# Two-block transformer kernel on one core: meta rows first, a short first gather in layer one, and its closing norm by column halves

## The chip, the cores and the metric

The kernel runs on one core of a Trainium2 chip. The metric is the device time of one execution in microseconds (us), lower is better. Engines are named as the profile names them: PE (TensorE), DVE (VectorE), ACT (ScalarE), POOL (GpSimd), and SP, the sync engine, which here issues nearly all weight transfers.

## The reference, cut to what matters

Two transformer blocks over 256 tokens of width 1024, batch 1, all float32. Block one puts 16 learned meta rows ahead of the tokens and runs attention and a gated convolution; both blocks end in a mixture of 32 experts, of which each token takes two.

```python
h = jnp.concatenate([meta, x], axis=1)
mix = hybrid_mixer(rms_norm(h, pre_mix_norm[l]), ...)       # z = norm(h) @ w_in, attention, convolution, w_out
h = h + rms_norm(mix, post_mix_norm[l])
ffn = hier_moe(rms_norm(h, pre_ffn_norm[l]), ...)           # one group of 4, then 2 of its 8 experts; D_FF = 256
h = h + rms_norm(ffn, post_ffn_norm[l])                     # the norm at the end of layer one
# second block: differential attention and retention, w_out_2, then 32 experts of hidden size 512
routed = sum over the token's 2 experts of  weight * (silu(t @ w_gate[e]) * (t @ w_up[e])) @ w_down[e]
```

## The kernel before

Everything is written out by hand: each engine has its own instruction stream, and semaphores (`ev(name)`, `nth(name, n)`) order them. "Layer one" is the expert layer of block one (tag `m1`), "layer two" that of block two (`m2`).

**Weights.** They stream through `ring`, 12 slots of 1 MB (128 partitions x 2048 float32; `RING`, `CH`). SP issues the loads in the order of use; load number n waits until PE has counted `chunk_used` up to n - 11, so a load goes out when the slot 12 places earlier has been read. Layer one has 16 pairs of experts with six chunks each: two of gates, two of ups, two of downs. `FIRST_ORDER` puts the gates of pair n+1 ahead of the downs of pair n. The two gate chunks of pair 2 have homes of their own outside the ring (`m1_homes`). Before the first load of layer one that needs a freed slot (`place == base + RING`), SP issues the homes and the shared expert's up weights, waits for `gathered` to reach `KC` = 8, and issues the shared expert's down weights (L552).

**Routing and gather.** Each expert has 64 slots (`CAP`). The router's logits give `routed`; five small matmuls (`positions_of`) count places; DVE (`place`) turns them into a one-hot matrix `onehot` of 512 packed slots (`SLOTS`). The normed tokens are held as a high and a low part (`xs_high` by ACT, `xs_low` by DVE in `split_low`, L1959), and PE multiplies both with the one-hot (`gather`, L1274, 32 matmuls of 512 columns), which copies every slot's token exactly. ACT and DVE copy the result out of PSUM to `xgP`, and `bring` copies a pair's window of it to `xg2`. In layer two the kernel already works differently: `gather_fixed` (L1280, 32 matmuls of 256 columns) gathers only the slots of experts 0 to 3, from a small matrix `fixed`, and `gather_rest` packs all slots later.

**Pairs of layer one** (`first_layer` on each engine). `products(0, n)` are the gates of pair n, `products(1, n)` its ups (L1529, both experts' 64 slots side by side), `turn_hidden`, `turn_weights` (L1413, L1419) are transposes, `down` (L1439) the down products, `scatter` (L1459) adds a frame of two pairs to the sums in PSUM banks 0 to 3. `products(0, n)` reads two ring chunks and frees both at its end, and so do `products(1, n)` and `down`.

**Ends.** At the start, ACT squares each of two token tiles and the meta rows (`mean_square`), DVE scales them, PE transposes them (`turn_first_tokens`, L1972 and L1975), ACT and DVE copy them out as `xT`, and the products of `w_in` begin (L2564). At the end of layer one DVE multiplies the sums by the gain row (L2438), ACT squares them, and DVE adds the normed sum to `h` (L2444); then PE transposes `h` (L1992, `turn_tokens`) for block two's products (L2576).

Of the kernel before, what the change touches and what calls it, by code (L numbers as in the profile page):

```python
# [7 lines left out]
ALU = mybir.AluOpType  # L8
ACT = mybir.ActivationFunctionType
# [11 lines left out]
P = 128  # L21
# [100 lines left out]
def two_block_kernel(nc, t, out):  # L122
    ctx = ExitStack()
    with ctx:
        def sb(name, shape, dt=F32):
# [32 lines left out]
            "starts_shared": ("mixa", 3), "o2_gained": ("mixa", 4), "half_summed": ("gathered", 2 * KC + 1), "half_sq": ("fine_ms", 2),  # L158
            "fixed": ("zq_ready", 5), "m1_home_used": ("colsp", 1), "fixed_pe": ("colsp", 3), "fixed_vector": ("kr_turned", 3),
            "fixed_scalar": ("convG_ready", 4), "o4_scale": ("lag_ready", 1), "result0_right": ("lam_b", 1), "early0": ("x_in0", 48), "early1": ("x_in0", 48),  # L160
            "half_eps": ("fine_root", 2), "restored": ("fine_r", 1), "half_gained": ("h_ready", 6),
            "mixed1": ("h_ready", 0), "h_two": ("h_ready", 2), "mixed2": ("h_ready", 4),
        }

# [233 lines left out]
        GATHER_BANKS = {"m1": (6, 0, 1, 2, 3, 5, 6, 0), "m2": (0, 1, 2, 3, 0, 1, 2, 3)}  # L398
# [109 lines left out]
        def _(sp):  # L508
# [37 lines left out]
            def load_shared_rest():  # L546
# [3 lines left out]
                    .then_inc(ev("shared_up_in"), 16)  # L550
                sp.wait_ge(ev("gathered"), KC)
# [3 lines left out]
            def load_first_layer(cfg):  # L555

                for i, (pair, j) in enumerate(FIRST_ORDER):
# [86 lines left out]
            sp.dma_start(meta, t["meta_tokens"][:, :]).then_inc(ev("meta_in"), 16)  # L644
# [151 lines left out]
        def moe_scalar(act, cfg):  # L796
# [5 lines left out]
            def take_fixed(f):  # L802

                act.wait_ge(*nth("fixed_pe", f // 2 + 1))
# [50 lines left out]
            def first_layer():  # L855

                take_gates(0)
                act.wait_ge(*nth("starts_shared", 1))
                bring(1, 1, ev("xg"))
                for n in range(PAIRS):  # L860
                    take_turned_hidden(n)
                    if n + 1 < PAIRS:
                        take_gates(n + 1)
                    if n == SHARED_DOWN:
# [44 lines left out]
            def first_slots():  # L909

                take_gathered(1)
                take_gathered(3)
                act.wait_ge(ev("placed"), 5 * TURN[tag] - 1)
                second = window(1)
                for half in range(2):
                    act.wait_ge(ev("xgP_even"), 4 * turn + 2 * half + 2)
                    act.wait_ge(ev("xgP_odd"), 4 * turn + 2 * half + 2)
                    act.activation(xg2[:, 0, 4 * half:4 * half + 4, CAP:2 * CAP], xgP[:, 4 * half:4 * half + 4, second],
                                   ACT.Copy).then_inc(ev("xg"), 1)
# [2004 lines left out]
```

## Time and profile before

| | |
|---|---|
| median of 3 runs | 973.68 us (973.63 to 974.27) |
| profiled execution, its own time | 976.36 us |
| its span | 974.6 us, 1.76 us shorter |
| granted TensorE clock over the span | 0.986 |
| PE busy | 911.2 us, 93% |
| DMA | 339.86 MB, 349 GB/s on average |
| chain that ended last | PE 74%, DMA 16%, DVE 6%, ACT 2% |

A row of the timeline gives start, duration, engine, line, operation, what it writes and reads, the count of merged instructions, and in brackets the idle time just before with what ended it. PE has two records for each float32 matmul with float32 operands and one for each transpose and each matmul of the gathers. PE's ends are modelled, so its busy share does not tell how near it is to its peak.

### The profile page before, as it was taken

The page shows a single profiled execution, that of the slowest core. Times are in us where ns is not written, and L with a number is a line of the kernel's source. Part 1 is how long each engine was busy: PE and PEld are TensorE (multiplying, and loading weights), DVE is VectorE, ACT ScalarE, POOL GpSimd, SP SyncE. Part 2 cuts the span into 40 slices and gives each one's busy share as a digit, 9 for nine tenths or more (in the row PEclk, how much of TensorE's full clock was granted, in tenths as well). Part 3 has the DMA queues.
Part 4 walks back from the last instruction along what each step waited for, and adds up shares of the span by engine and source line. Part 5 has one row for each costly group of instructions (what it writes and reads, how often), then busy time and mean ns, then how long its engine had stood idle before and what let it go on. Part 6 is the DMA issues. An engine that isn't in the chain of part 4 may idle for free.

```text
span 974.6 us, 11515 instructions
## 1 busy us (share of the span) xinstructions
PE 911.2 (93%) x4589; PEld 483.8 (50%) x4589; DVE 270.4 (28%) x612; ACT 207.6 (21%) x443; POOL 23.3 (2%) x60
## 2 busy tenths in 40 slices
PE   7999999999899997999999999999998888899996
PEld 5777566555565555866557353333333333333332
DVE  3356158232111214132226142222111122201213
ACT  4233253222131214023333021111001111101112
POOL 4001200000000000000000000000000000000000
PEclk9999999999999999999998999999999999999998
DMA  9950466999999999745376999999999999999994
GB/s 314 391 190 1 179 247 223 422 421 422 420 421 420 422 421 387 265 151 173 133 296 254 409 392 424 427 427 426 428 427 427 429 430 428 429 427 424 421 419 184
DMA packets 55479, 339.86 MB, mean 349 GB/s; under 512 B 10014, under 2 KB 11186, under 8 KB 26243
## 3 DMA queue, kind: packets, MB, share of 16 engines
q1 hardware_dynamic: 49264, 337.07, 85.1%
q10 hardware_dynamic: 5746, 1.91, 0.8%
q8 instruction: 36, 0.59, 0.3%
q0 software_dynamic: 416, 0.16, 0.1%
q14 instruction: 17, 0.13, 0.0%
HBM read 338.07 MB, written 1.05 MB: 348 GB/s over the span
## 4 chain that ended last, share of the span: by engine, by line
PE 74%; DMA 16%; DVE 6%; ACT 2%; issue 1%; SPq 0%; DVEq 0%; ACTq 0%
PE ps L1375 16%; PE ps L1439 14%; PE ps L1529 9%; DMA ring<-in_expert_w_down_dram 9%; PE ps L2576 8%; PE ps L2725 5%; PE ps L2792 4%; PE ps L1459 3%; DMA ring<-in_w_gate_dram 2%; DMA ring<-in_w_up_dram 2%; DMA ring<-in_expert_w_up_dram 2%; PE ps L2564 1%; PE ps L1413 1%; PE ps L1274 1%; PE ps L1653 1%
## 5 line engine op out<-in xcount | busy, mean ns | idle before, releaser
L1375 PE MATMUL ps<-ring,work 128*64 128x512 f32 x1000 | 223.9, 598 | 9.2 <-DMA ring<-in_expert_w_up_dram 6.5
L1375 PEld LDWEIGHTS ps<-ring,work 128*64 128x64 f32 x1000 | 75.8, 137 | 144.8 <-issue 139.7
L1439 PE MATMUL ps<-ring,work 128*64 128x512 f32 x568 | 132.7, 609 | 9.5 <-ACT work L833 4.9
L1529 PE MATMUL ps<-ring,work 128*64 128x256 f32 x992 | 110.7, 380 | 4.5 <-DMA ring<-in_w_gate_dram 2.6
L1529 PEld LDWEIGHTS ps<-ring,work 128*64 128x64 f32 x992 | 73.8, 137 | 45.3 <-issue 15.2
L2576 PE MATMUL ps<-xT,ring 128*128 128x256 f32 (+1 forms) x384 | 85.7, 381 | 0.2 <-DVE xT L2000 0.2
L1439 PEld LDWEIGHTS ps<-ring,work 128*64 128x64 f32 x568 | 41.9, 139 | 83.5 <-issue 69.8
L2576 PEld LDWEIGHTS ps<-xT,ring 128*128 128x128 f32 x384 | 72.1, 190 | 11.3 <-issue 1.2
L833 ACT ACTIVATE work<-ps 128x256 f32<-128x256 f32 (+1 forms) x31 | 15.1, 487 | 292.3 <-PE ps L1413 292.3
L1042 DVE TENSOR_TENSOR work<-work,ps 128x512 f32<-128x512 f32 x14 | 9.6, 688 | 196.3 <-PE ps L1375 196.3
L1459 PE MATMUL ps<-parts 128*128 128x512 f32 x184 | 52.7, 415 | 5.3 <-DVE parts L1079 4.8
L2725 PE MATMUL ps<-ring,work 128*128 128x512 f32 x128 | 55.8, 593 | 0.4 <-issue 0.4
L1459 PEld LDWEIGHTS ps<-parts 128*128 128x128 f32 x184 | 31.7, 188 | 34.0 <-DVE parts L1079 14.9
L2792 PE MATMUL ps<-ring,xT 128*128 128x512 f32 x96 | 41.9, 592 | 0.0
L2725 PEld LDWEIGHTS ps<-ring,work 128*128 128x128 f32 x128 | 24.1, 190 | 29.8 <-issue 29.8
L821 ACT ACTIVATE work<-work 128x512 f32 x58 | 36.7, 636 | 6.5 <-DVE starts_i L1262 3.3
L839 ACT ACTIVATE work<-ps,small 128x512 f32<-128x512 f32 x14 | 9.6, 687 | 114.1 <-PE ps L1439 105.9
L1064 DVE TENSOR_SCALAR work<-ps,small 128x512 f32<-128x512 f32 x15 | 11.3, 750 | 75.8 <-PE ps L1439 69.4
L827 ACT ACTIVATE work<-ps 128x256 f32<-128x256 f32 (+1 forms) x30 | 14.4, 481 | 83.8 <-PE ps L1375 81.4
L1413 PE MATMUL ps<-ident,work 128*128 128x128 f32 x96 | 19.6, 313 | 10.7 <-DVE work L1042 8.3
L2792 PEld LDWEIGHTS ps<-ring,xT 128*128 128x128 f32 x96 | 18.1, 190 | 21.1 <-issue 21.0
L1413 PEld LDWEIGHTS ps<-ident,work 128*128 128x128 f32 x96 | 14.1, 208 | 28.4 <-DVE work L1042 15.7
(413 smaller groups left out, 832.8 us busy)
## 6 DMA issues: line engine op xcount, KB each, us to landing
ring<-in_expert_w_gate_dram SPq DMA_DIRECT2D x20, 2048.0 KB, 17.1
ring<-in_expert_w_up_dram SPq DMA_DIRECT2D x20, 2048.0 KB, 17.3
ring<-in_w_up_dram SPq DMA_DIRECT2D x32, 1024.0 KB, 16.7
ring<-in_w_down_dram SPq DMA_DIRECT2D x32, 1024.0 KB, 16.4
ring<-in_expert_w_down_dram SPq DMA_DIRECT2D x16, 2048.0 KB, 18.5
ring<-in_w_gate_dram SPq DMA_DIRECT2D x30, 1024.0 KB, 18.1
ring<-in_expert_w_gate_dram SPq DMA_DIRECT2D x23, 1024.0 KB, 11.9
ring<-in_expert_w_up_dram SPq DMA_DIRECT2D x22, 1024.0 KB, 11.2
```

The lines of the kernel that those rows point to most:

```text
L821: act.activation(xg2[:, buf, :, CAP * e:CAP * e + CAP], xgP[:, :, window(2 * pair + e)], ACT.Copy)\
L827: act.activation(sil[:, 0:ff], ps[:, 4, 0:ff], ACT.Silu).then_inc(ev(f"sil{sfx}"), 1)
L833: act.activation(hT[:, 0:ff // P, :], src.rearrange("p (c s) -> p c s", s=P), ACT.Copy)\
L1064: dve.tensor_scalar(y[:, 0:512], ps[:, 6, :], slot_weight, None, ALU.mult).then_inc(ev(f"y0{sfx}"), 1)
L1375: mm = pe.matmul(ps[CAP * e:CAP * e + CAP, 4 + which, 0:ff], slots, chunks[e][:, k, :], start=(k0 + k == 0), stop=(k0 + k == KC - 1), skip ...
L1413: tr = pe.transpose(ps[:, bank, at + c * P:at + (c + 1) * P], hs[:, c:ff:fc], ident[:, :])
L1439: mm = pe.matmul(ps[CAP * e:CAP * e + CAP, 6 + half, :], hT[:, c0 + k, CAP * e:CAP * e + CAP], columns(chunks[e], k, half), start=(c0 + k ...
L1459: mm = pe.matmul(ps[:, 2 * tt + half, :], scat[:, tt, :].bitcast(F32R), v[:, 512 * half:512 * half + 512].bitcast(F32R), start=first and p ...
L1529: mm = pe.matmul(ps[CAP * e:CAP * e + CAP, 4 + which, 0:ff], slots, chunk_row(chunks[e], k), start=(k == 0), stop=(k == KC - 1), skip_grou ...
L2576: mm = pe.matmul(ps[:, bank, 0:cols_], ws[k // 4][:, k % 4, c * P:(c + 1) * P], xT[:, k, COLS - cols_:COLS], start=(k == 0), stop=(k == KC ...
L2725: mm = pe.matmul(ps[:, out_bank(tt, half), :], lhs[:, 2 * j + k, tt * P:(tt + 1) * P], w_[:, k, 512 * half:512 * half + 512], start=(j + k ...
L2792: mm = pe.matmul(ps[:, banks[tt], :], xT[:, 4 * j + k, META + tt * P:META + (tt + 1) * P], w_[:, k, :], start=(j + k == 0), stop=(j == 1 a ...
```

## The change

Three places change.

1. **Start.** The meta rows' transfer moves from SP (third in its queue) to ACT (first in its queue), and ACT, DVE and PE take the meta rows before the two token tiles.
2. **Opening of layer one.** The order of layer two is taken over: `gather_fixed` for experts 0 to 3, `products(0, 0)`, `products(1, 0)`, `products(0, 1)`, and then `gather_rest` in two halves, one ahead of `turn_hidden(0)` and one ahead of `down(0)`. The four copies of windows into `xg2` for the first two pairs fall away, since the short gather is copied there directly. SP no longer waits for `gathered` at the first load; the shared down weights go out ten ring loads later.
3. **Norm at the end of layer one.** The last scatter counts `experts_summed` three times (left half; right half of tile 0; right half of tile 1), squares and gain products go by halves of 512 columns, and PE runs three products of constants (128x512) before it transposes tile 0 of `h` and one before tile 1.

```diff
@@ SP
             def load_shared_rest():
...
+            def load_shared_down():
                 sp.wait_ge(ev("gathered"), KC)
                 sp.dma_start(shared_down, ...)
...
+                    if place == cfg["base"] + RING + 10:
+                        load_shared_down()
-            sp.dma_start(meta, t["meta_tokens"][:, :]).then_inc(ev("meta_in"), 16)
@@ PE, layer one
-            def gather():
...
+                if which == 0 and n > 1:
+                    pe.wait_ge(ev("xg"), n * 2 - 2)
                 if which == 0 and n:
-                    pe.wait_ge(ev("xg"), n * 2 + 2)
                     pe.wait_ge(ev("sil"), n)
...
                 products(0, 0)
                 for n in range(PAIRS):
                     products(1, n)
+                    if n + 1 < PAIRS:
+                        products(0, n + 1)
                     if n == 0:
                         turn_weights(0)
-                    if n + 1 < PAIRS:
-                        products(0, n + 1)
+                        gather_rest(range(KC // 2))
...
                     if n + 1 < PAIRS:
                         turn_weights(n + 1, bank=5, at=256)
+                    if n == 0:
+                        gather_rest(range(KC // 2, KC))
...
-                gather()
+                gather_fixed()
                 first_layer()
@@ DVE, place(): layer one now does what layer two did
-            if tag == "m2":
+            if True:
                 chain(dve.scalar_tensor_tensor(posm, pos, 1.0, routed, ALU.add, ALU.mult))
+                if tag == "m1":
+                    share_slots(dve, chain)
                 for tt in range(TT):
                     dve.tensor_tensor(fixed[:, tt, :]..., ALU.is_equal).then_inc(ev("fixed"), 1)
-                split_low(dve, tag, 1)
+                for tt in range(TT) if tag == "m1" else (1,):
+                    split_low(dve, tag, tt)
@@ DVE, first_layer()
                 build_weighted(0, 0)
-                take_weights(0, 0, bank=7, at=0)
+                dve.memset(xgP[:, :, SLOTS:SLOTS + CAP], 0.0).then_inc(ev("placed"), 1)
+                take_slot_weight(0)
+                dve.wait_ge(ev("scat"), 1)
+                weighted_hidden(0, 0)
+                build_weighted(1, 1)
+                for f in range(0, KC, 2):
+                    take_gathered(f)
+                dve.wait_ge(ev("gathered"), KC)
+                dve.tensor_scalar(scat_first..., ALU.is_gt).then_inc(ev("scat"), 1)
@@ ACT, start
+            act.dma_start(meta, t["meta_tokens"][:, :]).then_inc(ev("meta_in"), 16)
...
+            mean_square(act, "n0", 2, meta, metan, (ev("meta_in"), 16), META)
             for tt in range(TT):
                 mean_square(act, "n0", tt, h[:, tt, :], xs[:, tt, :], (ev(f"x_in{tt}"), 16))
-            mean_square(act, "n0", 2, meta, metan, (ev("meta_in"), 16), META)
@@ end of layer one, ACT
+                for tt in range(TT):
+                    act.wait_ge(ev("experts_summed"), extra * (3 * PAIRS) + 1)
+                    if tt:
+                        act.wait_ge(*nth("o2_gained", 2))
+                    act.activation(junk_row[:, 0:512], ps[:, 2 * tt, :], ACT.Square, ...)     # left half
+                    act.wait_ge(ev("experts_summed"), extra * (3 * PAIRS) + (2 + tt))
+                    act.activation(junk_row[:, 512:D], ps[:, 2 * tt + 1, :], ACT.Square, ...) # right half
+                    act.activation(root[:, tt:tt + 1], mean_sq[:, tt:tt + 1], ACT.Sqrt, bias=low_eps[:, tt:tt + 1])
@@ end of layer one, DVE
+            gained2(1, 0)
+            low_part_eps(0)
+            gained2(0, 0)
+            for tt in range(TT):
+                if tt:
+                    low_part_eps(1)
+                dve.wait_ge(ev("mean_sq"), nth_row("o2", tt))
+                gained2(tt, 1)
                 one_over(dve, "o2", tt, chain)
                 dve.scalar_tensor_tensor(h[:, tt, :], ...).then_inc(ev("h_two"), 1)
@@ PE, after layer one
             for tt in range(TT):
+                constant_products(pe, 6, (3, 1)[tt])
                 turn_tokens(pe, "n2", tt)
```

PE's order at the opening of layer one, first as it was (`parts` holds the split tokens and the one-hots; `ring,work` with 64x256 are gates and ups, with 64x512 the downs; `ident,work` are transposes):

```order
L2770 MATMUL ps<-work,xT 128x256 x8
L1274 MATMUL ps<-parts 128x512 x32
L1529 MATMUL ps<-ring,work 64x256 x32
L1419 MATMUL ps<-ident,work 128x128 x2
L1529 MATMUL ps<-ring,work 64x256 x16
L1413 MATMUL ps<-ident,work 128x128 x2
L1419 MATMUL ps<-ident,work 128x128 x2
L1439 MATMUL ps<-ring,work 64x512 x8
```

and the same stretch of the change:

```order
L2797 MATMUL ps<-work,xT 128x256 x8
L1297 MATMUL ps<-parts 128x256 x32
L1535 MATMUL ps<-ring,work 64x256 x48
L1414 MATMUL ps<-ident,work 128x128 x2
L1291 MATMUL ps<-parts 128x512 x16
L1408 MATMUL ps<-ident,work 128x128 x2
L1414 MATMUL ps<-ident,work 128x128 x2
L1291 MATMUL ps<-parts 128x512 x16
L1434 MATMUL ps<-ring,work 64x512 x8
```

The 32 matmuls of 512 columns moved from before the first products to between the third set of products and the first downs, in two halves, and 32 matmuls of 256 columns stand in their old place.

SP's queue at the same place, first as it was (the first row is the last of the 12 ring loads that need no slot of layer one; `work<-in_w_gate_dram` are the homes):

```order
L516 DMA ring<-in_w_down_dram 128x2048 x2
L543 DMA work<-in_w_gate_dram 128x2048
L543 DMA work<-in_w_gate_dram 128x1792
L543 DMA last_piece<-in_w_gate_dram 128x256
L549 DMA xs<-in_w_sh_up_dram 128x2048
L552 DMA work<-in_w_sh_down_dram 128x2048
L516 DMA ring<-in_w_up_dram 128x2048 x2
```

and in the change:

```order
L556 DMA xs<-in_w_sh_up_dram 128x2048
L523 DMA ring<-in_w_up_dram 128x2048 x2
L523 DMA ring<-in_w_gate_dram 128x2048 x2
L523 DMA ring<-in_w_down_dram 128x2048 x2
L523 DMA ring<-in_w_up_dram 128x2048 x2
L523 DMA ring<-in_w_gate_dram 128x2048 x2
L561 DMA work<-in_w_sh_down_dram 128x2048
L523 DMA ring<-in_w_down_dram 128x2048 x2
```

The shared down weights moved behind ten ring loads.

## Rows read from the trace of the kernel before

**Rows 1.** Windows over layer one: busy per engine, granted clock, DMA share, GB/s

```profile
155.00:160.00 5.00, 5.00 (x37) 3.47 (x38) 4.58 (x18) 2.68 (x6) 0.00 (x0) 1.00 0.37 108
160.00:165.00 5.00, 5.00 (x48) 3.08 (x46) 3.55 (x18) 1.65 (x3) 0.00 (x0) 1.00 0.87 334
...
345.00:365.00 20.00, 17.82 (x116) 9.86 (x115) 4.22 (x9) 3.74 (x8) 0.00 (x0) 1.00 1.01 422
```

**Rows 2.** Chain that ended last, the end of layer one: start, us, what

```profile
341.95 22.86 DMA ring<-in_w_up_dram
```

**Rows 3.** Timeline of SP's queue at the opening of layer one

```profile
157.12 0.33 SPq L552 DMA_DIRECT2D work<-in_w_sh_down_dram  x1
...
160.72 0.80 SPq L516 DMA_DIRECT2D ring<-in_w_up_dram  x2
164.17 0.80 SPq L516 DMA_DIRECT2D ring<-in_w_gate_dram  x2
168.14 0.80 SPq L516 DMA_DIRECT2D ring<-in_w_down_dram  x2
172.71 0.81 SPq L516 DMA_DIRECT2D ring<-in_w_up_dram  x2
...
184.17 0.80 SPq L516 DMA_DIRECT2D ring<-in_w_down_dram  x2
```

**Rows 4.** Timeline of DVE and PE at the opening of layer one

```profile
145.53 0.22 DVE L1826 TENSOR_TENSOR_SCAN first_slot<-ones,ps 128x32 f32<-128x32 f32 x1 [0.88 <-PE ps L1908]
...
146.77 0.49 DVE L1841 TENSOR_SCALAR parts<-from_one,small 128x512 fp32r<-128x512 f32 x1
...
157.02 7.13 PE L1529 MATMUL ps<-ring,work 128*64 128x256 f32 x64
...
164.44 3.67 PE L1529 MATMUL ps<-ring,work 128*64 128x256 f32 x32
...
169.03 3.65 PE L1439 MATMUL ps<-ring,work 128*64 128x512 f32 x16 [0.26 <-ACT work L833]
```

**Rows 5.** Timeline at the opening of layer two; the last row is from the chain

```profile
520.90 0.23 DVE L1819 SCALAR_TENSOR_TENSOR work<-ps,routed_r 128x64 f32<-128x64 f32 x1 [1.98 <-PE ps L1908]
...
521.84 2.20 DVE L1959 SCALAR_TENSOR_TENSOR parts<-h,small,parts 128x1024 fp32r<-128x1024 f32 x1
...
522.06 4.07 PE L1280 MATMUL ps<-parts 128*128 128x256 f32 x32
...
525.52 1.66 DVE L1836 TENSOR_SCALAR work<-ps,gk 128x256 f32<-128x256 f32 x4 [0.37 <-PE ps L1280]
...
526.15 4.05 PE L1375 MATMUL ps<-ring,work 128*64 128x512 f32 x17
...
562.42 7.31 PE ps L1274 x32
```

**Rows 6.** Timeline of the start; the last row is of the DMA issues

```profile
7.57 1.06 ACT L1929 ACTIVATE xs<-h 128x1024 f32<-128x1024 f32 x1 [0.88 <-DMA h<-in_x_dram]
...
8.96 1.04 ACT L1929 ACTIVATE work<-work 16x1024 f32<-16x1024 f32 x1
...
10.09 1.16 PE L1972 MATMUL ps<-ident,xs 128*128 128x128 f32 x8 [0.95 <-DVE xs L2252]
...
11.43 1.05 PE L1975 MATMUL ps<-ident,work 16*128 16x16 f32 x8 [0.19 <-DVE work L2254]
...
pos_i<-in_positions_dram ACTq DMA_DIRECT2D x2, 0.5 KB, 5.5
```

**Rows 7.** Timeline of the norm after layer one; the last row is a window

```profile
376.76 2.43 DVE L2438 TENSOR_TENSOR xs<-ps,gain_row 128x1024 f32<-128x1024 f32 x2 [1.29 <-PE ps L1459]
...
380.77 3.46 PE L1992 MATMUL ps<-ident,h 128*128 128x128 f32 x16 [4.04 <-DVE h L2444]
...
380.82 1.28 DVE L2444 SCALAR_TENSOR_TENSOR h<-xs,small,h 128x1024 f32<-128x1024 f32 x1
...
381.00:382.00 1.00, 1.00 (x6) 1.00 (x6) 1.00 (x1) 0.00 (x0) 0.00 (x0) 0.50 1.06 387
```

More of the change, by code:

```diff
@@ L907, in pair @@
                 take_down(m, sfx)
[L909 to L919, printed above, removed]
-                    if half == 0:
-                        take_gathered(5)
-                        take_gathered(7)
-                act.wait_ge(ev("placed"), 5 * TURN[tag])
-            if tag == "m1":
-                first_slots()
-            else:
-                for f in (2, 3, 6, 7):
-                    take_fixed(f)
+            for f in (2, 3, 6, 7):
+                take_fixed(f)
             first = EARLIER[tag]
@@ L1284, in gather_fixed @@
                     pe.wait_ge(ev("xs_high"), TT * turn_ + tt + 1)
[L1285 removed]
+                    pe.wait_ge(*fixed_ev(tag, "fixed", tt + 1))
                     for f in range(KC):
@@ L1462, in scatter, with sum_up @@
                 return mm
+            def sum_up(n, sfx=""):
+                scatter(n, 0, False, True, sfx).then_inc(ev("experts_summed"), 1)
+                pe.wait_ge(ev(f"y_parts{sfx}"), n * 4 + 4)
+                for tt in range(TT):
+                    for v in (y_high, y_low):
+                        mm = pe.matmul(ps[:, 2 * tt + 1, :], scat[:, tt, :].bitcast(F32R), v[:, 512:D].bitcast(F32R),
+                                       start=False, stop=(v is y_low), skip_group_check=True)
+                    mm.then_inc(ev("experts_summed"), 1)
             def getter(pair, turn):
@@ L1524, in products @@
                 for k in range(KC):
-                    if which == 0 and n == 0 and k % 4 == 0:
-                        pe.wait_ge(ev("xg"), 1 + k // 4)
+                    if which == 0 and n == 0:
+                        pe.wait_ge(*fixed_ev(tag, "fixed_scalar" if k % 4 > 1 else "fixed_vector", k // 4 * 2 + k % 2 + 1))
                     for e in range(2):
-                        slots = xgP[:, k, 0:CAP] if n == 0 and e == 0 else xg2[:, n % 2, k, CAP * e:CAP * e + CAP]
+                        slots = xg2[:, n % 2, k, CAP * e:CAP * e + CAP]
                         mm = pe.matmul(ps[CAP * e:CAP * e + CAP, 4 + which, 0:ff], slots, chunk_row(chunks[e], k),
@@ L1702, in last_two @@
                 last_scatter(1)
-            for half in range(2):
-                mm = scatter(EARLIER[tag] + (PAIRS if tag == "m1" else LAST_A) - 1, half, False, tag == "m1")
-            mm.then_inc(ev("experts_summed"), 1)
+            sum_up(EARLIER[tag] + (PAIRS if tag == "m1" else LAST_A) - 1)
             pe.wait_ge(ev("rounds"), TURN[tag])
@@ L1729, in more_rounds @@
                         down(get, used, j, n, "_x")
-                        for half in range(2):
-                            mm = scatter(n, half, False, True, "_x")
-                        mm.then_inc(ev("experts_summed"), 1)
+                        sum_up(n, "_x")
             if tag == "m1":
@@ L2247, in _ @@
             dve.memset(mean_sq, 1.0).then_inc(ev("consts"), 1)
+            one_over(dve, "n0", 2, chain, META)
+            dve.tensor_scalar(metan, meta, rstd[0:META, 2:3], None, ALU.mult).then_inc(ev("xs_ready"), 1)
             for tt in range(TT):
```

155 lines of the change are left out of this document (77 added, 78 removed).

## The prediction, made before the changed kernel was run

> **What bounds the kernel now.** I read the slices of the page first, then the windows of layer one, the chain, and SP's queue. From 165 us to the end of layer one the 16 DMA engines are full at 420 to 422 GB/s with no pause, while PE idles 2.2 of the last 20 us [rows 1]; the chain there passes through a ring load that took 22.9 us from issue to landing, because some nine loads stood ahead of it [rows 2]. So layer one ends when its stream of weights ends. A ring load is 128x2048 float32, 1.049 MB, at 422 GB/s 2.485 us. What counts is when the stream starts and whether it runs dry; how fast PE works in between counts only through the slots that it frees. The start, attention and block two's products are bound by PE (93% busy over the span). Layer two is fed by the same ring, but its code is unchanged, so whatever comes before shifts it whole.
>
> **Where the stream begins before.** SP issues the shared down weights at 157.12, then two loads each at 160.72, 164.17, 168.14 and 172.71 [rows 3], as PE ends products(0,0), products(1,0), products(0,1) and down(0). From 155 to 165 us 108 and 334 GB/s moved [rows 1], 2.21 MB or 5.24 us at full rate, so the stream is worth a full-rate start at 165 - 5.24 = 159.8. The first of these windows alone, 0.54 MB or 1.28 us, gives 158.7 for the load issued at 157.12: a load that finds the queues empty counts as started 1.6 us after its issue. From 159.8 on, the shared load and ten ring loads are 11 x 2.485 = 27.3 us and end at 187.1. The next pair goes out at 184.17 [rows 3], early enough.
>
> **Part 1, the opening of layer one.** *DVE up to the first copies.* From 145.53: masked positions and two fixed one-hots 0.94 us (520.90 to 521.84 in layer two), three small operations for the shared frames, some 0.66 at the pitch of their neighbours, two splits of 2.20, then the placing operations that now come behind them, 1.24 (145.53 to 146.77) [rows 4, 5]. Sum 145.5 + 0.94 + 0.66 + 4.4 + 1.24 = 152.8. PE's 32 short matmuls took 4.07 us with a wait in it [rows 5]; begun at 149.0, when the shared gate ends, they are through the first groups by 152.5, so DVE sets the time. The first product follows the first copy by 0.63 us (525.52 to 526.15) [rows 5]: 153.4, where 157.02 stands now [rows 4]. This is what the change wins: 3.6 us.
>
> *PE from there to the end of down(0).* Two sets of products 7.05 us (157.02 to 164.07), a third 3.6 [rows 4], the transposes of the weights 0.4, half the long gather 3.65 (half of 7.31) [rows 5], two small sets of transposes 0.6, the other half 3.65, and down(0), whose slots are free 3.68 us after its start (169.03 to 172.71) [rows 3, 4]. Sum 22.6; 153.4 + 22.6 = 176.0, against 172.7 before. The long gather is only put off: PE does it all the same, and 32 short matmuls more. On DVE the long one-hots, the weights of the experts and the first weighted one-hot take about 8.2 us after the copies (estimate from the same operations in their old place, 155 to 163.6 us) and are ready near 162.5, before PE's transposes want them at 164.1; that cover is 1.5 us.
>
> *The stream.* Slots are freed by twos at 157.1, 160.6, 164.1, then not until 176.0. Full-rate start 157.1 + 1.6 = 158.7; six loads end at 158.7 + 14.9 = 173.6. The queues then stand empty until 176.0 + 1.6 = 177.6: 4.0 us without data. Four more loads and, now behind them, the shared down weights: 177.6 + 5 x 2.485 = 190.0, against 187.1. **Layer one ends 2.9 us later.** Moving the shared load back gives it no cover: before, it filled the time in which nothing else could be loaded. The next pair of slots comes 3 us later than 184.17, so at 187.3, plus 1.6 below 190.0: no second gap, but only 1.1 us to spare.
>
> At this place the Trainium skill (DMA: Bandwidth & Descriptors, "Latency and other measured facts") would have it milder: it gives the first byte of such a transfer about 0.6 us after issue and puts most of the fixed cost behind the last byte. By that the gap would be 3.0 us and the loss 1.9. The row with its slow first window decides for me, and my sum does not use the page.
>
> **Part 2, the start.** Before, ACT squares tile 1 as soon as it lands (7.57) and the meta rows after it (8.96), one every 1.39 us; PE transposes tile 1 from 10.09 and the meta rows from 11.43, and products begin at 12.48 [rows 6]. With the meta rows first, tile 1's transposes are the last: if the meta rows land by 4.8 us, tile 1 is still taken at 7.57 and its transposes begin at 10.1 to 10.3 in place of 11.43. Gain 1.3 less up to 0.2 for the 64 KB that now go ahead of tile 1: **1.2 us**. When the meta rows land no row shows: on SP they queued behind the tiles. The nearest row, the positions on ACT's queue, took 5.5 us to land [rows 6]; put first at 0.8, that would be 6.3, ACT would take tile 1 at 9.1, and the gain would be a loss of 0.3. But the positions are 128 pieces of 4 bytes, the meta rows 16 of 4 KB, nearer to the tiles; I take early, and keep the loss as an end. What follows the start is PE-bound up to layer one, so all shifts.
>
> **Part 3, the norm after layer one.** Before, two gain products of 1.22 us and the update of h [rows 7] set tile 0 at 380.71 and tile 1 at 382.10. By halves: ACT cannot start before 376.3, when its table is loaded; one left half comes for DVE while it waits, and h of tile 0 is done near 380.3, 0.4 earlier. But tile 1 now has its second gain product (0.7) between, and its h comes near 382.7, 0.6 later, and block two's first product waits for both. Against that, PE's clock was granted at 0.50 (1.2 GHz) after 4.04 us of idling [rows 7]; with the constant products it may stay at 2.4 GHz, and the four transposes that DVE waits for, now some 0.22 each (3.46 / 16), save 0.5. **Net 0.0**, between -0.5 and +0.6 us, the upper end if the clock falls anyway.
>
> **The sum.** +2.9 - 1.2 + 0.0 = +1.7 us. The profiled execution spans 974.6 and ran 976.36, 1.76 more around it, and the median run is 973.68, so its own time would go to 978.1, and the runs shown to **975.4 us**. A run cannot tell less than 0.2%, 1.95 us, from no change; the sum lies just inside.
>
> **The rivals.**
> *The stream never runs dry (faster).* If PE reaches the end of down(0) before 172.0, with the stream's last loads still under way, only the earlier start is left: the stream gains 159.8 - 158.7 = 1.1 us, with the start 2.3, and the run takes 971.4. It needs PE 4 us quicker than the rows give, or loads issued further ahead. For it: PE's early products. Against: 12 slots are all there are, and the order of PE is written out. Chance 9%. In between, a smaller gap than mine (PE ahead by 1 to 2 us, or the milder latency) gives 973.4 to 974.4; 15%.
> *The meta rows land late (slower).* From 4.8 us on each us of delay costs one; at 6.3 the start loses 0.3, total +3.2, 976.9. Chance 15%.
> *A second wait in the opening (slower).* The 1.5 us of cover on DVE, or the 1.1 us before the slots of down(1), are used up: PE waits for the weighted one-hot, or a second gap opens. Each us over costs one; with 1.5 us, 976.9. Chance 15%. The clock that falls in spite of the constant products adds 0.6 to any case.
> *Forecast:* 974.4 to 976.4, chance 46%.
>
> **The numbers.** Range 973.0 to 977.6: it holds the forecast, the late meta rows, one more wait and part of the smaller gap, and leaves out the stream that never runs dry and both slow cases together. Faster by over 0.2% (below 971.7) 9%, slower by over 0.2% (above 975.6) 42%: the two slow cases and the upper part of the forecast; within, 49%.
>
> **What would show it.** In the changed trace: the product of the first w_in chunk 1.2 us earlier; first product of layer one 3.6 us earlier relative to the routing; SP's issues at 157.1, 160.6, 164.1 less 1.2, then none for 12 us; a hole of about 4 us in the DMA's rate ahead of 177 less 1.2; after it full rate; layer one's last ups landing 1.7 us later. No hole, or a hole with layer one's end not later, would break the argument: then PE and not the stream sets that end. A hole at 190 would be the second wait. If TensorE's clock shows 0.50 around 381 us, the constant products did not hold it.

## The result and the profile after

| | before | changed |
|---|---|---|
| median of 20 executions | 974.48 us | 977.55 us |
| lowest to highest | 973.62 to 977.19 | 973.93 to 984.71 |
| profiled execution, own time | 976.36 us | 976.06 us |
| its span | 974.6 us | 974.3 us |

The ratio is 1.0040, 95% interval 1.0024 to 1.0057: slower by 0.4%, where 975.4 us (0.18%) was forecast. (The ratios here and below are not those of the two medians; these give 1.0032, or 3.1 us.) The median itself is just inside the stated range of 973.0 to 977.6, but that is luck: what put it there is no term of the forecast. Two things stand side by side here. The profiled execution is no slower than that of before, and the lowest of the 20 are 0.3 us apart. But 9 of the 20 executions of the changed kernel lie more than 5 us above its lowest, and none of before. I use that count below for every kernel ("long executions"): a profile of one execution cannot show it.

First the profile after, at the places that the prediction named. The start, in the timeline (start, duration, engine, line, operation, writes<-reads, count, idle before):

```profile
4.24 1.04 ACT L1939 ACTIVATE work<-work 16x1024 f32<-16x1024 f32 x1
...
6.97 1.04 ACT L1939 ACTIVATE xs<-h 128x1024 f32<-128x1024 f32 x1
...
8.71 2.03 PE L1990 MATMUL ps<-ident,xs 128*128 128x128 f32 x16
...
10.74 2.68 PE L2591 MATMUL ps<-ring,xT 128*128 128x416 f32 x7
```

The meta rows were there when ACT was ready for them, tile 1 is squared at 6.97 and no longer at 7.57 [rows 6], and the first product of `w_in` is at 10.74 in place of 12.47: 1.73 us, not 1.2. The opening of layer one:

```profile
143.68 0.22 DVE L1824 SCALAR_TENSOR_TENSOR work<-ps,routed_r 128x64 f32<-128x64 f32 x1 [0.88 <-PE ps L1916]
...
150.56 1.66 DVE L1844 TENSOR_SCALAR work<-ps,gk 128x256 f32<-128x256 f32 x4
...
151.20 10.58 PE L1535 MATMUL ps<-ring,work 128*64 128x256 f32 x96 [0.17 <-DVE work L1844]
...
161.90 3.93 PE L1291 MATMUL ps<-parts 128*128 128x512 f32 x16
...
169.89 3.65 PE L1434 MATMUL ps<-ring,work 128*64 128x512 f32 x16
```

and SP's queue, and the windows (busy per engine, granted clock, DMA share, GB/s):

```profile
154.87 0.80 SPq L523 DMA_DIRECT2D ring<-in_w_up_dram  x2
...
161.77 0.82 SPq L523 DMA_DIRECT2D ring<-in_w_down_dram  x2
173.56 0.81 SPq L523 DMA_DIRECT2D ring<-in_w_up_dram  x2
...
177.87 0.44 SPq L561 DMA_DIRECT2D work<-in_w_sh_down_dram  x1
185.03 0.80 SPq L523 DMA_DIRECT2D ring<-in_w_down_dram  x2
```

```profile
165.00:170.00 5.00, 5.00 (x26) 3.94 (x26) 2.21 (x4) 1.93 (x5) 0.00 (x0) 1.00 1.01 428
170.00:175.00 5.00, 5.00 (x32) 2.21 (x34) 2.03 (x5) 1.95 (x3) 0.00 (x0) 1.00 0.36 126
175.00:180.00 5.00, 5.00 (x50) 3.33 (x48) 0.48 (x1) 0.00 (x0) 0.00 (x0) 1.00 0.96 395
345.00:365.00 20.00, 18.00 (x118) 9.90 (x114) 4.22 (x9) 3.74 (x8) 0.00 (x0) 1.00 1.01 420
```

The routing is through 1.85 us earlier than in [rows 4] (143.68 against 145.53); relative to it the first product stands 7.52 us behind in place of 11.49, so 3.97 us were won (3.6 forecast). Then SP issues nothing for 11 us, and the stream has its hole: 126 GB/s from 170 to 175, which is 3.5 us of the 5 empty at 422 GB/s, and another 0.3 in the next window at 395, so 3.8 us where 4.0 were forecast. Behind it the rate is full (405 to 429 in each window of 5 us up to 200, 420 or 421 from there on) up to the end of layer one, as before. The term of 1.6 us between an issue to empty queues and the start at full rate holds too: the loads issued at 154.87 moved 293 GB/s from 155 to 160, which is a start at 156.5. The end of layer one and the norm:

```profile
370.75 3.65 PE L1434 MATMUL ps<-ring,work 128*64 128x512 f32 x16 [0.47 <-ACT work L843]
...
377.29 2.84 PE L1980 MATMUL ps<-from_one,ident 128*128 128x512 f32 x6
380.20 1.16 PE L2009 MATMUL ps<-ident,h 128*128 128x128 f32 x8
...
380.92 1.28 DVE L2471 SCALAR_TENSOR_TENSOR h<-xs,small,h 128x1024 f32<-128x1024 f32 x1
...
383.85 8.44 PE L2603 MATMUL ps<-xT,ring 128*128 128x256 f32 x38 [0.43 <-DVE xT L2017]
```

```profile
381.00:382.00 1.00, 1.00 (x6) 0.39 (x4) 1.00 (x1) 0.60 (x3) 0.00 (x0) 1.00 1.01 375
```

and the same two places in the trace of before:

```profile
370.27 3.65 PE L1439 MATMUL ps<-ring,work 128*64 128x512 f32 x16 [0.47 <-ACT work L833]
...
384.47 5.85 PE L2576 MATMUL ps<-xT,ring 128*128 128x256 f32 x26 [0.24 <-DVE xT L2000]
```

The last downs began at 370.27 before and begin at 370.75 now, 0.48 later in spite of a routing 1.85 earlier: layer one lost 2.3 us. Block two's first product stood at 384.47 and stands at 383.85: the norm won 1.1 us, with the clock granted at 1.00 where [rows 7] has 0.50. In this one execution the parts add up to -1.85 + 2.3 - 1.1 = -0.6, and nothing in it explains the 3.1 us of the medians. The experiments had to find where the long executions lose their time.

### The profile page after: what moved, and what is told of

The parts are those of the page before. It is cut to its first block, busy times and chain, and to the rows that moved or that the text cites. A ratio compares the mean times of both kernels' runs of the same rounds, so it can differ in the third digit from the quotient of the medians.

```text
span 974.3 us, 11599 instructions
## 1 busy us (share of the span) xinstructions
PE 914.9 (94%) x4629; PEld 489.0 (50%) x4629; DVE 272.8 (28%) x620; ACT 207.3 (21%) x447; POOL 22.9 (2%) x60
## 3 DMA queue, kind: packets, MB, share of 16 engines
HBM read 338.07 MB, written 1.05 MB: 348 GB/s over the span
## 4 chain that ended last, share of the span: by engine, by line
PE 76%; DMA 16%; DVE 5%; ACT 2%; issue 1%; POOL 0%; SPq 0%; DVEq 0%; ACTq 0%; POOLq 0%
PE ps L1370 16%; PE ps L1434 14%; PE ps L1535 9%; DMA ring<-in_expert_w_down_dram 9%; PE ps L2603 8%; PE ps L2752 5%; PE ps L2820 4%; PE ps L1454 3%; DMA ring<-in_w_gate_dram 2%; DMA ring<-in_w_up_dram 2%; DMA ring<-in_expert_w_up_dram 2%; PE ps L1291 2%; PE ps L2591 1%; PE ps L1408 1%; PE ps L1975 1%
## 5 line engine op out<-in xcount | busy, mean ns | idle before, releaser
L1454 PE MATMUL ps<-parts 128*128 128x512 f32 x176 | 50.4, 415 | 4.4 <-DVE parts L1089 4.4
L837 ACT ACTIVATE work<-ps 128x256 f32<-128x256 f32 (+1 forms) x30 | 14.4, 481 | 85.6 <-PE ps L1370 82.8
L1408 PEld LDWEIGHTS ps<-ident,work 128*128 128x128 f32 x96 | 14.2, 208 | 28.1 <-DVE work L1052 15.7
```

Source lines behind the costliest of these rows:

```text
L837: act.activation(sil[:, 0:ff], ps[:, 4, 0:ff], ACT.Silu).then_inc(ev(f"sil{sfx}"), 1)
L1408: tr = pe.transpose(ps[:, bank, at + c * P:at + (c + 1) * P], hs[:, c:ff:fc], ident[:, :])
L1454: mm = pe.matmul(ps[:, 2 * tt + half, :], scat[:, tt, :].bitcast(F32R), v[:, 512 * half:512 * half + 512].bitcast(F32R), start=first and p ...
```

## The experiments

Every table gives the median, the lowest and highest execution, how many lie more than 5 us above the kernel's own lowest, and the ratio to before's executions on the same chip. Before had 26 to 35 of them beside each table, and none was long. The kernels of one table ran on one chip; e5 to e8 and e13 to e15 ran on the same one.

### Which part brings the long executions

Four kernels: the changed one again, and three in which one of its three parts is taken back. The edits are the parts of the diff above, undone:

```diff
 e2:  -  norm by halves, sum_up, constant_products      (end of layer one as before)
 e3:  -  gather_fixed, order of products, place of the shared down weights   (opening as before)
 e4:  -  meta rows first (transfer, squares, transposes)       (start as before)
```

> The changed kernel itself once more, to see its scatter beside the runs of three kernels that each leave one part out. Its profiled execution is no slower than that of before (span 974.3 against 974.6), yet the median of its executions is 0.4% above, and they scatter from 973.9 to 984.7 with a granted clock from 0.995 down to 0.986. Theory: some executions get TensorE's clock lowered at a place where it stays high in others, and one of the three parts brings this. Expected: a spread of 974 to 985 again, median 976 to 979. Rival: the spread was that of one chip or one hour; then all executions lie within 973.9 to 976.

> The change without its part 3: the norm at the end of layer one is as before, with no constant products. Theory A (the constant products and the shorter idling at 380 us bring the scatter, because PE no longer rests there): executions lie within 2.5 us of each other, at 973.7 + 2.3 - 1.8 = 974.2 or up to 1 above. Theory B (the opening brings it): the spread of 974 to 985 stays. Without the halves block two starts 1.1 us later than in the changed kernel, so the fastest execution is near 975.0.

> The change without its part 2 (opening of layer one as before). By the traces the start gives 1.8 us and the norm 1.1, so the fastest execution is near 973.7 - 2.9 = 970.8. Theory B (the opening, with PE running the long gather and the idle places of its products shifted, brings the scatter): all executions within 2 us of that. Theory A (norm): spread of 8 to 10 us above it remains.

> The change without its part 1 (the meta rows last again). The start is 1.8 us later, so the fastest execution is near 973.9 + 1.8 = 975.7. Both theories keep the spread of 8 to 10 us; only if the start brings it (theory C: PE works earlier and longer without a rest) does it go.

| | median | lowest to highest | long | ratio (95%) |
|---|---|---|---|---|
| changed kernel again | 975.95 | 972.85 to 985.14 | 5 of 11 | 1.0036 (1.0009, 1.0063) |
| without the norm | 976.52 | 975.75 to 983.85 | 2 of 11 | 1.0037 (1.0018, 1.0056) |
| without the opening | 978.77 | 971.01 to 982.24 | 8 of 12 | 1.0032 (1.0007, 1.0056) |
| without the early meta rows | 977.14 | 974.88 to 978.07 | 0 of 12 | 1.0023 (1.0014, 1.0032) |

One further execution of the changed kernel took 3320.16 us and is left out of its row. Theories A (norm) and B (opening) fall: without either part the long executions stay. They go only without the early meta rows, which only theory C had; what is left there, 0.23%, is opening and norm together, measured one by one below. The kernel without the opening shows both faces: four executions at 971.0 to 971.2, 3 us below before, and eight at 976.8 to 982.2. All four profiles happened to catch short executions.

### The start by itself, and the queue that its transfer takes

The same start alone (e5); the transfer of the meta rows first on SP's queue in place of ACT's (e6); the transfer alone moved, with the old order of work (e7); and e6's start with the norm (e8):

```diff
 e5:  before + part 1 of the change
 e6:  e5, and
-            act.dma_start(meta, ...)
+            sp.dma_start(meta, ...)        # ahead of the two token tiles
 e7:  before, and
-            sp.dma_start(meta, ...)        # behind the token tiles
+            act.dma_start(meta, ...)       # ahead of the positions
 e8:  e6 + part 3 of the change
```

> The kernel before with the change's start alone: meta rows' transfer first on ACT's queue, meta rows computed first. So far every kernel that holds this start has executions 5 to 11 us above its fastest (changed kernel again 5 of 11, without the norm 3 of 11, without the opening 8 of 12), the one without it none in 12. Theory C (the start brings the scatter by itself): fastest near 973.7 - 1.8 = 971.9, and a third to two thirds of the executions at 977 to 984. Rival (it needs the opening or the norm behind it): all executions at 971.5 to 974.5.

> The kernel before with the change's start, but with the meta rows' transfer first on SP's queue, ahead of the two token tiles, in place of first on ACT's. Theory C1 (in some executions the meta rows land up to 10 us late when ACT's queue issues them, ACT waits for them with the token tiles behind, and PE idles at the start): no scatter any more, executions within 2.5 us, at 973.7 - 1.3 = 972.4. Theory C2 (the transfer is not late; PE, working from 4 us without a rest, gets its clock lowered somewhere later): scatter as with ACT's queue.

> The kernel before with only the transfer moved: meta rows first on ACT's queue, but still computed last. Theory C1: the meta rows are wanted at 8.96 us here, 4.7 us later than at 4.24, so their lateness is hidden up to that point; executions that were 5 to 11 us above the fastest are now at most 1 to 6 above, the fastest at 973.5. Theory C2 (the order of PE's work and its clock): the order is the old one, so no scatter, 973 to 976 as before. A third possibility is that the transfers of the token tiles or of w_in on SP's queue are delayed by it; then the scatter is as large as with the full start.

> The start with the meta rows first on SP's queue and the norm by halves, the opening of layer one as before: the parts that the traces show to gain, without the one that loses. Theory C1: 973.7 - 1.3 - 1.1 = 971.3, all executions within 2.5 us, so faster than before by 0.2 to 0.3%. Theory C2, or theory A (constant products): executions up to 982 as without the opening.

| | median | lowest to highest | long | ratio (95%) |
|---|---|---|---|---|
| e5 start alone | 979.49 | 972.92 to 981.58 | 7 of 12 | 1.0036 (1.0015, 1.0057) |
| e6 meta on SP | 974.13 | 972.70 to 978.86 | 3 of 12 | 1.0004 (0.9990, 1.0018) |
| e7 transfer alone | 975.27 | 973.27 to 980.58 | 2 of 12 | 1.0011 (0.9999, 1.0023) |
| e8 meta on SP, norm | 972.32 | 970.91 to 978.20 | 2 of 12 | 0.9985 (0.9971, 1.0000) |

The start alone brings them (e5's expectation counts 3 of 11 without the norm; by the rule of the tables it is 2, and one more lies 4.0 us above), and this time two profiles caught long executions (spans of 979.6 in e5 and 978.8 in e7). C1 is refuted: with the transfer on SP's queue (e6, e8) 5 of 24 are still long, and in e5 ACT squares the meta rows at 4.16 us, so they were not late. The time goes 40 us further on. ACT's timeline in e5 (ACTq rows are its DMA issues, with the time that the issue held its instruction stream), and PE's behind it:

```profile
27.24 0.34 ACTq L2077 DMA_DIRECT2D gain_row<-in_post_mix_norm_dram  x1
27.61 0.64 ACTq L714 DMA_DIRECT2D tables<-in_w_group_router_dram  x1
28.27 0.68 ACTq L715 DMA_DIRECT2D tables<-in_w_expert_router_dram  x1
...
29.00 5.17 ACTq L716 DMA_DIRECT2D tables<-in_b_group_router_dram  x1
34.20 10.56 ACTq L717 DMA_DIRECT2D tables<-in_b_expert_router_dram  x1
44.80 1.22 ACT L2082 ACTIVATE work<-ps 128x258 f32<-128x258 f32 x4 [15.98 <-issue]
```

```profile
42.40 0.19 PE L2628 MATMUL ps<-ident,work 16*32 16x16 f32 x1
46.00 7.95 PE L2638 MATMUL ps<-ring,work 128*128 128x512 f32 x16 [3.41 <-ACT work L2082]
```

ACT issues the gain row, the router's weights and its biases in the middle of its own work. The five are wanted only behind the attention, but until the last of them is through ACT takes up nothing behind them: here until 44.80, 17.5 us. Behind them stand the copies out of PSUM for which PE waits. PE waits 3.41 us, and during the wait its clock falls (granted clock third from the right):

```profile
36.00:44.00 8.00, 6.58 (x34) 5.16 (x32) 1.62 (x5) 0.00 (x0) 0.00 (x0) 1.00 1.06 386
44.00:52.00 8.00, 6.00 (x10) 3.24 (x11) 0.60 (x1) 3.19 (x5) 0.00 (x0) 0.57 0.75 274
```

The level of 0.50 (1.2 GHz) stood from 44 to 51 us, so that the 16 matmuls took 7.95 us in place of 5.40. The same rows of the kernel before and of the changed one:

```profile
28.98 10.55 ACTq L710 DMA_DIRECT2D tables<-in_b_group_router_dram  x1
39.57 1.84 ACTq L711 DMA_DIRECT2D tables<-in_b_expert_router_dram  x1
41.46 1.22 ACT L2066 ACTIVATE work<-ps 128x258 f32<-128x258 f32 x4 [12.99 <-issue]
...
42.65 5.40 PE L2622 MATMUL ps<-ring,work 128*128 128x512 f32 x16 [0.41 <-DVE work L2323]
```

```profile
26.98 4.54 ACTq L720 DMA_DIRECT2D tables<-in_b_group_router_dram  x1
31.55 7.67 ACTq L721 DMA_DIRECT2D tables<-in_b_expert_router_dram  x1
39.27 1.22 ACT L2084 ACTIVATE work<-ps 128x258 f32<-128x258 f32 x4 [12.53 <-issue]
...
40.81 5.40 PE L2649 MATMUL ps<-ring,work 128*128 128x512 f32 x16 [0.30 <-DVE work L2338]
```

Before, the copies end at 41.46 + 1.22 = 42.68 and PE starts at 42.65: this place had no cover left. In the profile after, the issues happen to be through at 39.2; in e7 it was 43.05, with 2.73 us of waiting. So theory D: in part of the executions these issues end too late for PE, and these are the long ones. The expectations below add that the start takes PE to this place earlier. That is so in e7 (its last small transpose at 41.33, before's at 42.06), but not in e5 (42.40). What both have is longer issues: the five take 17.5 us in e5 and 16.8 in e7, 14.5 before and 13.1 to 14.4 in the seven other profiles with them in their old place.

### The five issues moved

The test is one edit: the issues go behind ACT's copies of the keys, where ACT idled for 12.8 us. It is made in the changed kernel (e9), in the one before (e10), in the one without the opening (e11), and in the changed one together with a second edit that fills the hole (e12):

```diff
-            act.dma_start(gain_row[:, :], ...)        # ACT, ahead of the copies L2084
-            load_router(act, ...)
...
                 act.activation(kT[0:NOPE, hh, :], ...)
+            act.dma_start(gain_row[:, :], ...)
+            load_router(act, ...)
@@ e12 also
-                    if place == cfg["base"] + RING + 10:
+                    if place == cfg["base"] + RING + 6:
                         load_shared_down()
```

> The changed kernel, with ACT's five issues (gain row, router weights, router biases) moved from ahead of its copies for the convolution (25 us) to behind its copies of the keys (53 us), where ACT idles for 12.8 us. In the two profiled executions that were long, the last of these issues held ACT's instruction stream until 43.05 and 44.80 us, PE waited 2.7 and 3.4 us for the copy behind it and its clock then stood at 0.50 for 8 us; in the others it ended at 38.8 to 41.4, before or just as PE wants the copy. Theory D (this blocked issue is the scatter, and the earlier start only brings PE to the place before the issue is through): executions between 972.9 and 976 and none above 977, median 974.0. Rival (the scatter comes from something else behind the start, such as the clock by itself): 5 of 12 executions at 980 to 985 as before.

> The kernel before with the same five issues moved. In its profiled execution the issue ended at 41.42, ACT's copies at 42.68, and PE waited 0.41 us, so its cover is nearly nothing. Theory D: the median falls by 0.3 to 1.0 us to about 973.8, since the executions at 975 to 977 go. Rival: no change, 974.6.

> The start and the norm of the change, the opening of layer one as before, the five issues moved. Without the move 4 of 12 executions ran 971.0 to 971.2 and 8 ran 976.8 to 982.2. Theory D: all executions at 970.5 to 973, median 971.2, faster than before by 0.35%; the difference to the changed kernel with the issues moved is then the price of the opening, 2.3 us by the profiles. Rival (the norm's constant products or the clock): a part still at 977 to 982.

> The changed kernel with the five issues moved, and with the shared down weights issued four ring loads earlier, ahead of the first load that waits for the slots freed at 173.56 us. They have a home of their own and wait only for the long gather, done at 169.9, so their 2.5 us of transfer fall into the hole of the stream (170 to 175 us). By my account the hole costs what it leaves empty: 2.3 us less, so 971.5 to 972, as without the opening. Rival (PE, not the stream, sets the end of layer one after the changed opening, or the loads behind it come later by as much): same as the changed kernel with the issues moved, 974.

| | median | lowest to highest | long | ratio (95%) |
|---|---|---|---|---|
| e9 changed | 975.03 | 973.73 to 977.19 | 0 of 12 | 1.0004 (0.9995, 1.0012) |
| e10 before | 975.04 | 973.09 to 975.54 | 0 of 11 | 0.9998 (0.9989, 1.0007) |
| e11 without the opening | 971.21 | 970.51 to 973.15 | 0 of 7 | 0.9971 (0.9960, 0.9982) |
| e12 changed, hole filled | 975.21 | 973.17 to 977.98 | 0 of 11 | 1.0014 (1.0003, 1.0025) |

Theory D holds in this: the long executions go when the five issues are moved. Over all kernels with the meta rows' transfer moved and the issues in their old place (the 20 timed first, e1 to e3, e5 to e8) 38 of 102 executions were long; with the issues moved, 0 of 42 (e9, e11, e12, and e13 below). The closest pair is e5 and e13, one edit apart and on one chip: 7 of 12 against 0 of 12. In e9's profile the five take 6.8 us (50.99 to 57.79), where they took 14.5 in the kernel before:

```profile
53.29 4.02 ACTq L720 DMA_DIRECT2D tables<-in_b_group_router_dram  x1
57.34 0.45 ACTq L721 DMA_DIRECT2D tables<-in_b_expert_router_dram  x1
```

While the two biases held ACT, the DMA engines moved 326 GB/s here (53.3 to 57.8 us) and 388 in the kernel before (29.0 to 41.4), with a busy share of 1.04 and 1.05; they were full in both. The same pair of layer two's router, issued at 148.57 in the profile after with 10 to 71 GB/s moving, took 1.1 us. In these three places the issues are longer where more traffic runs, but no run tells that the rate alone sets their length. The Trainium skill (Trainium Kernel Development and Optimization, "Key Constraints") says that transfers of all queues run on the same 16 DMA engines and that issuing from several engines "only saves the sequencer's issue time". Nothing here speaks against it, and the 12 to 16 us that the two biases held ACT show what such issue time can cost.

Expectations missed. E9's median is 1.0 above the 974.0 expected, and two of its executions are at 977.2. E10 did not get faster: before had no long executions to lose. E12 is no faster than e9. Its profile shows part of the reason, windows first, then SP's queue:

```profile
170.00:175.00 5.00, 5.00 (x27) 2.10 (x28) 2.78 (x6) 1.98 (x4) 0.00 (x0) 1.00 0.87 342
185.00:190.00 5.00, 5.00 (x44) 2.99 (x42) 1.62 (x3) 0.75 (x2) 0.00 (x0) 1.00 0.83 313
```

```profile
171.14 0.33 SPq L561 DMA_DIRECT2D work<-in_w_sh_down_dram  x1
174.72 0.80 SPq L523 DMA_DIRECT2D ring<-in_w_up_dram  x2
178.17 0.80 SPq L523 DMA_DIRECT2D ring<-in_w_gate_dram  x2
186.19 0.80 SPq L523 DMA_DIRECT2D ring<-in_w_down_dram  x2
```

The first hole is nearly filled (342 against 126 GB/s), but a second opens at 185 to 190, because the next slots come at 186.19 and the stream is now ready for them sooner. These slots are freed by PE, 41.4 us behind the routing in e12 as in e9, and 38.6 before. PE is busy without a pause from 170 to 180 and has 32 short matmuls more to do ahead of these downs; I read this as PE's order, and not the place of one transfer, setting how late the stream is. This execution came to layer one 1.3 us late (SP's first issue at 156.04, in e9 at 154.72), and its last downs begin at 370.54, where e9's begin at 370.51: 1.3 us of the hole came back, not 2.3. In the medians nothing is seen even of that (1.0014 against e9's 1.0004), and why is open. So that the stream of weights sets the end of layer one rests on the profiles: the full rate behind the hole, and the last downs 224.6 to 224.9 us behind the routing in all ten profiles with the opening as it was, 226.9 to 227.5 in the six with the new one, and 225.7 in e12.

### Each part alone, without the long executions

> The kernel before with the change's start and the five issues moved. The start alone with the issues in their old place had 7 of 12 executions at 978 to 981.6. Theory D: none above 976; and a gain of 1.8 us from the profile, so a median of 975.0 - 1.8 = 973.2. Rival (the gain of the start is lost again before the end): 975.0.

> The kernel before with the change's opening of layer one and the five issues moved. By the stream in the profiles (last down products 2.3 us later relative to the routing) 975.0 + 2.3 = 977.3. Rival (the opening costs more than its place shows, because it shifts what follows to where the clock falls at the router of layer two, 1.7 us): 978.8.

> The kernel before with the norm by halves and the constant products, and the five issues moved. By the profiles block two starts 1.1 us earlier relative to the end of layer one: 975.0 - 1.1 = 973.9. Rival (together with the clock that is no longer lowered at 380 us the norm is worth more: in the kernel before with the issues moved the clock stood at 0.50 for 6 us there): 975.0 - 2 or more = 973.0 or less.

The edits are the three parts of the change, each put alone into the kernel before with the issues moved.

| | median | lowest to highest | long | ratio (95%) | in us |
|---|---|---|---|---|---|
| e13 start | 974.12 | 972.40 to 975.30 | 0 of 12 | 0.9988 (0.9979, 0.9998) | -1.2 |
| e14 opening | 977.66 | 976.89 to 979.34 | 0 of 9 | 1.0028 (1.0018, 1.0038) | +2.7 |
| e15 norm | 974.14 | 972.49 to 975.91 | 0 of 12 | 0.9991 (0.9980, 1.0002) | -0.9 |

The last column is the ratio less one times 974.6. The opening costs 2.7 us, between the two values asked about and within 1 us of the profile's 2.3. The start gains less than the 1.8 expected of e13; the norm's interval in e15 holds no change at all, and its gain rests on the profiles. The three add up to +0.6, and e9, all three together, has +0.4 (interval -0.5 to +1.2). Start and norm add up to -2.1; together (e11) they reach -2.8 (-3.9 to -1.8), which is not clear of that sum. If there is more than the sum, it may be the clock: in e11 it is not lowered at the router of layer two, where it is in 12 of the 17 profiles. The windows of the changed kernel and of e11, in this order:

```profile
510.00:524.00 14.00, 13.95 (x94) 13.98 (x95) 7.94 (x30) 5.14 (x7) 0.00 (x0) 0.76 0.82 329
```

```profile
510.00:524.00 14.00, 12.68 (x99) 10.80 (x100) 10.60 (x36) 5.77 (x9) 0.00 (x0) 1.00 0.66 266
```

From the first transposes of that stage to layer two's first product it is 17.83 us in the changed kernel (507.72 to 525.55) and 16.09 in e11 (505.26 to 521.35). That an earlier start or a shorter layer one causes it is not shown: the clock stays up in e3, e8 and e11, and also in e2 and e14, which have the longer layer one; it is lowered for some 7 us in the profile of before and for some 3.5 in e10.

## Why the prediction was wrong, step by step

**The step that failed** is one sentence: "What follows the start is PE-bound up to layer one, so all shifts." It holds for the execution in the profile after. In the two long executions that a profile caught, PE comes to the first products behind the small transposes at 41 to 42 us before ACT is through with its issues, waits 3.41 (e5) and 2.73 us (e7), and its clock stands at 1.2 GHz for some 6.8. That the long ones of the 20 were such executions follows from e9, in which they are gone with the issues moved; none of them was profiled. The rows of e5, and of e13, which differs from it by the moved issues alone:

```profile
46.00 7.95 PE L2638 MATMUL ps<-ring,work 128*128 128x512 f32 x16 [3.41 <-ACT work L2082]
...
58.75 14.19 PE L2592 MATMUL ps<-xT,ring 128*128 128x258 f32 x64
```

```profile
42.09 5.40 PE L2638 MATMUL ps<-ring,work 128*128 128x512 f32 x16 [0.30 <-issue]
...
52.30 14.19 PE L2592 MATMUL ps<-xT,ring 128*128 128x258 f32 x64
```

From nearly the same start (first product of `w_in` at 12.19 and 12.10 us) e5 is 0.8 us late at the last small transpose (42.40 against 41.61) and 6.45 at the second group, so 5.7 us are lost at this place, of 7.5 in the whole span (979.6 against 972.1). The trace of before had the warning: ACT idle for 12.99 us "<-issue", its copies done at 42.68, PE starting at 42.65. I had read ACT's queue at the start only, and none of my rivals was a wait in the attention's opening. With the issues moved, the changed kernel runs at 1.0004 of before, inside the bound; so without this place the forecast "within 0.2%" would have stood, though not its size: +0.4 us (-0.5 to +1.2) against +1.7. Why the issues last longer in these executions stays open.

**Part 1, the opening:** every row that was named came so. First product 3.97 us earlier (3.6), down(0) at 169.89, its slots free at 173.56, which is 29.9 behind the routing (176.0 - 145.5 = 30.5 in the sum), a hole of 3.8 us (4.0), full rate behind it. The rival of a second wait did not happen in the profile after: PE has no gap from 151.2 to 180 us, and the window from 185 to 190 moves 405 GB/s. The price is 2.3 us in the profile and 2.7 in e14, with 2.9 forecast. The 1.9 that I had estimated from the Trainium skill (DMA: Bandwidth & Descriptors, "Latency and other measured facts") is 0.4 and 0.8 off these two, my 2.9 is 0.6 and 0.2 off; they don't decide it. Nor does the hole: the 3.0 us that I gave for it beside the 1.9 take the shorter start of 0.6 us only where the stream starts again, and with it at both ends the hole is 4.0 as in my own sum. What I had not seen is that filling the hole does not undo the loss; my "1.1 us to spare" before a second gap was the sign of it.

**Part 2, the start:** mechanism right; the size is near in the timing, with some luck. It is 1.73 us in the profile (the second tile, too, could be squared 0.6 earlier) and 1.2 (0.2 to 2.0) in e13's timing, as forecast, but the profiles of e5 and e13 show only 0.3 and 0.4, for transposes that took longer (last section). The rival "the meta rows land late" did not happen: they were used at 4.24 and 4.16 us.

**Part 3, the norm:** mis-sized. Forecast 0.0, measured 1.1 in the profile and 0.9 in e15 (interval -1.9 to +0.2 us). I let tile 1's h come 0.6 us later than before. It is ready at 382.20 (380.92 + 1.28) against 382.10 [rows 7], and the layer ended 0.48 later, so it came 0.4 sooner. Then the transposes and copies behind it, at full clock, take 1.65 us to block two's first product (383.85), where they took 2.37 (384.47 - 382.10). The constant products did hold the clock: the 16 transposes take 1.16 us for each 8 in all nine profiles with them and 3.4 to 3.7 us together in all eight without. From the last downs to block two's first product it is 13.1 us in the nine and 13.9 to 14.2 in the eight.

**The sum:** -1.2 + 2.7 - 0.9 = +0.6 in place of +1.7; on top of it, 9 of 20 executions with 6 to 11 us more, which with the scatter of the rest lifted the median by another 2.5 (the 11 others have a median of 975.77, 1.3 above before's).

## What to carry to other kernels

A DMA issued from an engine that also computes is an instruction of that engine. Here two small ones held ACT for 11 to 16 us with 382 to 390 GB/s moving; put such issues where the engine idles and nobody waits behind them. "Idle <-issue" of many microseconds on an engine whose next copy ends just as PE wants it is cover of zero: an edit that brings PE there earlier, or makes the issues last 2 to 3 us longer, shows in the time. And where a profile shows one execution, look at the spread of the times before trusting a sum made from it: here the median moved by 3 us while the profiled execution stood still.

The version that beats both kernels is e11: start and norm of the change, the opening of layer one as it was, and the five issues moved, 0.9971 of before (7 executions).

## What the runs showed of the hardware

The same two small transfers, the router's biases, took 4.5 us to issue in e9 with the DMA engines at 326 GB/s, 12.4 us in the kernel before and 12.2 in the changed one at 388 and 384, and 15.0 and 15.7 us in the two long executions (e7, e5), both at 390. What decides between 12 and 15 was not found. Moving the meta rows' transfer to ACT's queue changes which of the two issues is the long one (10.55 and 1.84 before, 4.54 and 7.67 after; so in all ten profiles with the issues in their old place). Both profiled long executions have the transfer on ACT's queue. With it on SP's 3 of 12 were long against 7 of 12, too few to call a difference shown.

The 16 transposes of the token tiles at the start took 2.03 us in the changed kernel's profile and 2.06 in e3's, but 3.68 in e5, 3.54 in e13 and 3.68 in e6 (runs with the start alone), with the granted clock at 1.00 in the windows of all of them and PE's work before them the same. That is 1.4 us of the start's gain that an execution has or has not, and may be why e13 shows 1.2 and the profile 1.73; nothing in the profiles tells what it depends on.
